# One fp32 product with the identity at the end of each step of an RWKV recurrence

## The chip, the cores and the metric

The kernel runs on one core of one Trainium2 chip. The metric is device time in microseconds (us) for one execution of the whole program. Engines are named as in the profile: PE is TensorE's matmuls, PEld its weight loads, DVE is VectorE, ACT is ScalarE, POOL is GpSimd, SP issues the DMAs. "L2283" is line 2283 of the kernel.

## What is computed

The program is two stacks of blocks over 512 tokens of width 1024. The first stack has two layers with feed-forward parts and a mixer; the mixer of its second (odd) layer holds an RWKV-7 recurrence of 8 heads with a 64x64 state, next to a gated linear attention. The second stack has attention layers and convolutional feed-forward parts. The change touches the recurrence alone:

```python
def step(state, inp):
    r_t, w_t, k_t, v_t, kk_t, a_t = inp
    sa = jnp.einsum('bhij,bhj->bhi', state, -kk_t)
    state = (state * w_t[:, :, None, :] + sa[..., None] * (kk_t * a_t)[:, :, None, :]
             + v_t[..., None] * k_t[:, :, None, :])
    return state, jnp.einsum('bhij,bhj->bhi', state, r_t)
...
_, y = lax.scan(step, init, (tm(r), tm(decay), tm(k), tm(v), tm(kk), tm(a)))
y = head_norm(jnp.moveaxis(y, 0, 1), ln_g, ln_b, RK_NORM_EPS)
bonus = (jnp.sum(r * k * r_k, -1, keepdims=True) * v).reshape(B, S, RK_WIDTH)
return (y + bonus) * g
```

## The kernel before, in words

The program is written engine by engine: each stage has one instruction list per engine, and semaphores order them. TensorE works off its list strictly in the order of the code. The large products are split into high and low fp32r parts (`linear`, L403 to L405); the mixers use plain fp32 products, and each of those shows as two matmul records in the profile.

The RWKV mixer runs in three stages, `rwkv_features`, `rwkv_solve` and `rwkv_chunks`. The first two end their TensorE list with `warm`, 16 and 27 products of a 128x128 identity with 512 columns of X into a bank that nobody reads (L413). `rwkv_chunks`, the stage that the change touches, works through the 512 tokens in four blocks of 128 (index b, 0 to 3), and each block in four steps of 32 tokens (index c). For each block TensorE's list is:

- `before(b)`: score products (L2201) and three groups of transposes (`turn`, L2230). For b above 0 this stands after the steps of block b-1, and is followed by `output(b-1)` (L2296, L2299, L2305). From b = 2 on the first transposes wait until VectorE has finished `gate` of block b-2 (product_ready, signalled by L2436), which it works on after the steps of block b-1.
- `front(b)`: one more group of transposes, the other score products, and three groups of products with the solved 32x32 triangles (L2249, L2254, L2260). ScalarE copies each result out (L2365).
- `steps(b)`: four steps. Each waits for the state of the step before (state_ready), multiplies it (L2272, 16 records of 64x32 by 64x64), adds the values' part into bank 4 (L2278, 16 records of 32x64 by 32x64), waits for VectorE's corrected values (h_ready, from L2467), adds their part into bank 4 (L2283, 16 records of the same size) and signals psum_ready. VectorE then adds the decayed state (prepared by GpSimd, L2402) and writes the next state (L2473).

In blocks 1 to 3 the first three steps end with one piece each of the norm and gate of the block before: `mean` (L2207, 128x128 by 128x512), `variance` (L2212, the same size) and `gates` (L2217, four products of 64x128 by 64x128). VectorE does its share of that (L2418, L2424, L2431, L2436) after its state updates in steps 0, 2 and 3. In block 0 the steps end with L2283.

Bank 1, into which the new product writes, holds score products before the steps and a result that ScalarE has copied out (L2365) before the first step begins; it is next written by `before(b+1)`. `warm` starts a new accumulation each time, and X is not written during the stage. After block 3 come `output(3)` and the first part of the mixer's output product (L403 to L405).

Of the kernel before, what the change touches and what calls it, by code (L numbers as in the profile page):

```python
# [264 lines left out]
def program(nc, t):  # L265
# [4 lines left out]
    with ctx:  # L270
# [138 lines left out]
        def warm(pe, b, n):  # L409


            for _ in range(n):
                pe.matmul(bank[b][:, :], const["identity"], X[:, 0, :], start=True, stop=True)  # L413
# [1748 lines left out]
        def rwkv_chunks(at, RK, KD, BI, BV, TT, last, strict, incl, lora):  # L2162
# [13 lines left out]
            def heads(h):  # L2176
                return slice(64 * (h // 4), 64 * (h // 4) + 64), h % 4
# [11 lines left out]
            def cells(h):  # L2189
                at = P * (h % 4) + 64 * (h // 4)  # L2190
                return slice(at, at + 64)

            with stage_block() as block:
                @block.tensor
                def _(pe):
# [69 lines left out]
                    def steps(b):  # L2265
                        for c in range(4):
                            g = 4 * b + c
                            p = slice(C * c, C * c + C)
                            pe.wait_ge(state_ready.sem, state_ready.at(g + 1))
                            for h in TURNS:  # L2270
                                f, k = heads(h)
                                mm = pe.matmul(bank[3 - 3 * (h // 4)][p, k * 64:k * 64 + 64], W1[f, k, p],  # L2272
                                               ST[f, g % 5, k * 64:k * 64 + 64], start=True, stop=True)
                            mm.then_inc(qk_ready.sem, 1)

                            for h in TURNS:
                                f, k = heads(h)
                                pe.matmul(bank[4][f, k * 64:k * 64 + 64], KT2[p, cells(h)], VT[p, cells(h)], start=k == 0,  # L2278
                                          stop=False, skip_group_check=True)
                            pe.wait_ge(h_ready.sem, h_ready.at(g + 1))  # L2280
                            for h in TURNS:
                                f, k = heads(h)
                                mm = pe.matmul(bank[4][f, k * 64:k * 64 + 64], BT[p, cells(h)], SA[p, cells(h)], start=False,  # L2283
                                               stop=True, skip_group_check=True)
                            mm.then_inc(psum_ready.sem, 1)
                            if b and c < 3:
                                (mean, variance, gates)[c](b - 1)

# [21 lines left out]
                    for b in range(NB):  # L2310
                        front(b)
                        steps(b)
                        if b + 1 < NB:
                            before(b + 1)
                        output(b)
# [1394 lines left out]
```

## Time and profile before

| what | value |
|---|---|
| runs | 3828.8, 3830.62, 3837.8 us; median 3830.62 us |
| profiled execution, its own time | 3830.64 us |
| its span (first to last instruction) | 3828.9 us |
| mean granted TensorE clock | 0.977 of full speed |
| PE busy | 3677.8 us (96% of the span) |
| DVE, ACT, POOL busy | 1727.6, 1363.4, 539.6 us (45%, 36%, 14%) |

The span runs from the first to the last instruction of the program; all times in the rows are microseconds from its start. A busy TensorE says little by itself, since a matmul takes about twice as long at half the granted clock and is as busy then. So the clock is read beside the busy time: PEclk is the granted share of 2.4 GHz, 1.00 or 0.50 at any moment and in between only as a mean. In a line of the timeline, records of the same kind that follow one another are merged; the number after "x" counts them, the first number is the start of the first one, the second the time until the end of the last, and the bracket gives how long the engine idled before and for whom.

### The profile page before, as it was taken

The page shows a single profiled execution, that of the slowest core. Times are in us where ns is not written, and L with a number is a line of the kernel's source. Part 1 is how long each engine was busy: PE and PEld are TensorE (multiplying, and loading weights), DVE is VectorE, ACT ScalarE, POOL GpSimd, SP SyncE. Part 2 cuts the span into 40 slices and gives each one's busy share as a digit, 9 for nine tenths or more (in the row PEclk, how much of TensorE's full clock was granted, in tenths as well). Part 3 has the DMA queues.
Part 4 walks back from the last instruction along what each step waited for, and adds up shares of the span by engine and source line. Part 5 has one row for each costly group of instructions (what it writes and reads, how often), then busy time and mean ns, then how long its engine had stood idle before and what let it go on. Part 6 is the DMA issues. An engine that isn't in the chain of part 4 may idle for free. (4 is left out here: it accounts for less than half of the span.)

```text
span 3828.9 us, 47743 instructions
## 1 busy us (share of the span) xinstructions
PE 3677.8 (96%) x19066; PEld 3030.7 (79%) x19066; DVE 1727.6 (45%) x2269; ACT 1363.4 (36%) x1883; POOL 539.6 (14%) x465
## 2 busy tenths in 40 slices
PE   8999988999999999889999999999999999999998
PEld 7888866888888888567888887777887887878877
DVE  2224565322422244754522354555663535556643
ACT  3223533322332243432422243445343323444432
POOL 2103003110311030021311210001110010020110
PEclk9999998999999999978999999999999999999999
DMA  3222211222222222000222233322222333232222
GB/s 143 99 88 89 97 63 55 78 98 90 97 97 91 93 97 88 30 23 4 87 98 92 95 120 113 108 88 78 99 92 86 129 107 102 80 118 77 90 90 84
DMA packets 64190, 340.19 MB, mean 89 GB/s; under 512 B 7200, under 2 KB 14768, under 8 KB 34992
## 3 DMA queue, kind: packets, MB, share of 16 engines
q1 hardware_dynamic: 64048, 338.19, 24.8%
q8 instruction: 102, 1.67, 0.2%
q14 instruction: 40, 0.33, 0.0%
HBM read 331.87 MB, written 6.29 MB: 88 GB/s over the span
## 5 line engine op out<-in xcount | busy, mean ns | idle before, releaser
L403 PE MATMUL bank<-x_hi,w_hi 128*128 128x512 f32 (+1 forms) x3328 | 1298.6, 390 | 42.2 <-POOL x_lo L595 9.9
L404 PE MATMUL bank<-x_lo,w_hi 128*128 128x512 f32 (+1 forms) x3328 | 1283.0, 386 | 0.0
L405 PE MATMUL bank<-x_hi,w_lo 128*128 128x512 f32 (+1 forms) x3328 | 1282.9, 385 | 0.0
L367 DVE TENSOR_TENSOR w_lo<-raw,w_hi 128x2048 fp32r<-128x2048 f32 (+2 forms) x309 | 651.4, 2109 | 862.2 <-ACT w_hi L362 847.6
L403 PEld LDWEIGHTS bank<-x_hi,w_hi 128*128 128x128 f32 x3328 | 630.8, 190 | 187.2 <-issue 34.1
L362 ACT ACTIVATE w_hi<-raw 128x2048 fp32r<-128x2048 f32 (+1 forms) x300 | 517.8, 1727 | 683.8 <-PE bank L405 681.8
L404 PEld LDWEIGHTS bank<-x_lo,w_hi 128*128 128x128 f32 x3328 | 631.1, 190 | 123.5 <-issue 1.7
L405 PEld LDWEIGHTS bank<-x_hi,w_lo 128*128 128x128 f32 x3328 | 630.1, 189 | 124.7
L403 PE MATMUL bank<-f_g_hi,w_hi 128*128 128x512 f32 (+1 forms) x792 | 292.5, 369 | 0.0
L405 PE MATMUL bank<-f_g_hi,w_lo 128*128 128x512 f32 (+1 forms) x792 | 289.5, 366 | 0.0
L404 PE MATMUL bank<-f_g_lo,w_hi 128*128 128x512 f32 (+1 forms) x792 | 289.5, 366 | 0.0
L907 DVE TENSOR_TENSOR f_prod<-f_silu,bank 128x512 f32<-128x512 f32 x88 | 60.5, 688 | 450.1 <-ACT f_silu L865 450.1
L865 ACT ACTIVATE f_silu<-bank 128x512 f32<-128x512 f32 x88 | 52.8, 599 | 574.8 <-PE bank L405 574.8
L946 POOL TENSOR_TENSOR f_g_lo<-f_prod,f_g_hi 128x512 f32 (+1 forms) x88 | 114.0, 1295 | 803.7 <-ACT f_g_hi L867 803.7
L403 PEld LDWEIGHTS bank<-f_g_hi,w_hi 128*128 128x128 f32 x792 | 149.4, 189 | 25.2 <-issue 1.0
L404 PEld LDWEIGHTS bank<-f_g_lo,w_hi 128*128 128x128 f32 x792 | 149.3, 189 | 25.2 <-issue 1.0
L405 PEld LDWEIGHTS bank<-f_g_hi,w_lo 128*128 128x128 f32 x792 | 149.3, 189 | 24.2
L403 PE MATMUL bank<-c_g_hi,w_hi 128*128 128x512 f32 (+1 forms) x396 | 147.1, 372 | 7.1 <-DVE w_lo L367 7.1
L405 PE MATMUL bank<-c_g_hi,w_lo 128*128 128x512 f32 (+1 forms) x396 | 146.0, 369 | 0.0
L404 PE MATMUL bank<-c_g_lo,w_hi 128*128 128x512 f32 (+1 forms) x396 | 145.9, 368 | 0.0
L3473 ACT ACTIVATE work<-bank,cols 128x512 f32<-128x512 f32 x88 | 63.7, 774 | 175.0 <-DVE bank L3524 175.0
L3581 POOL TENSOR_TENSOR c_g_lo<-work,c_g_hi 128x512 f32 (+1 forms) x44 | 56.9, 1295 | 483.9 <-ACT c_g_hi L3482 483.9
(456 smaller groups left out, 4261.7 us busy)
## 6 DMA issues: line engine op xcount, KB each, us to landing
raw<-in_weights SPq DMA_DIRECT2D x221, 1024.0 KB, 4.8
raw<-in_weights SPq DMA_DIRECT2D x96, 704.0 KB, 4.0
raw<-in_weights SPq DMA_DIRECT2D x8, 768.0 KB, 4.2
x_kept<-X SPq DMA_DIRECT2D x2, 2048.0 KB, 13.4
X<-x_kept SPq DMA_DIRECT2D x2, 2048.0 KB, 10.7
work<-in_rpb SPq DMA_DIRECT2D x12, 256.0 KB, 5.1
stats<-in_rpb SPq DMA_DIRECT2D x12, 256.0 KB, 5.3
X<-in_x SPq DMA_DIRECT2D x8, 256.0 KB, 5.1
```

Source lines behind the costliest of these rows:

```text
L362: act.activation(w_hi[:, s, 0:size], raw[:, s, 0:size], ACT.Copy).then_inc(hi_ready.sem, 1)
L367: dve.tensor_tensor(w_lo[:, s, 0:size], raw[:, s, 0:size], w_hi[:, s, 0:size].bitcast(F32), ALU.subtract).then_inc(lo_ready.sem, 1)
L403: pe.matmul(out, wh[:, w], hi(k), start=first and n == 0, stop=False, skip_group_check=not group)
L404: pe.matmul(out, wh[:, w], lo(k), start=False, stop=False, skip_group_check=not group)
L405: mm = pe.matmul(out, wl[:, w], hi(k), start=False, stop=last and n == len(kts) - 1, skip_group_check=not group)
L865: act.activation(silu[:, u, :], bank[2 * u][:, :], ACT.Silu).then_inc(act_ready.sem, 1)
L907: dve.tensor_tensor(prod[:, u, :], silu[:, u, :], bank[2 * u + 1][:, :], ALU.mult).then_inc(product_ready.sem, 1)
L946: pool.tensor_tensor(g_lo[:, j, :], prod[:, u, :], g_hi[:, j, :].bitcast(F32), ALU.subtract).then_inc(rest_ready.sem, 1)
L3473: act.activation(out[:, u, :], bank[2 * u + n][:, :], ACT.Identity, bias=ccol("conv_b_2", l * 2 * FT + off + j), scale=ccol("conv_w_2", (l ...
L3581: pool.tensor_tensor(g_lo[:, j, :], prod[:, u, :], g_hi[:, j, :].bitcast(F32), ALU.subtract).then_inc(rest_ready.sem, 1)
```

## The change

After the last of L2283's products of a step, one call of `warm` is added: one product of the identity with X's first 512 columns, into bank 1. It has no wait and gives no signal. It runs in all 16 steps. `warm` itself is unchanged.

```diff
                                 mm = pe.matmul(bank[4][f, k * 64:k * 64 + 64], BT[p, cells(h)], SA[p, cells(h)], start=False,
                                                stop=True, skip_group_check=True)
                             mm.then_inc(psum_ready.sem, 1)
+                            warm(pe, 1, 1)
                             if b and c < 3:
                                 (mean, variance, gates)[c](b - 1)
```

## Rows read from the trace of the kernel before

**Rows 1.** Granted TensorE clock in 40 equal slices of the span, from the page.

```profile
PEclk9999998999999999978999999999999999999999
```

**Rows 2.** Busy time and granted clock by window, cut where the clock changes.

```profile
core 0: us, PE busy (x) PEld busy (x) DVE busy (x) ACT busy (x) POOL busy (x), PEclk, DMA share, GB/s
1676.00:1678.60 2.60, 1.71 (x47) 1.48 (x48) 0.82 (x2) 2.24 (x2) 0.00 (x0) 1.00 0.01 3
1678.70:1695.60 16.90, 15.32 (x189) 13.29 (x186) 6.65 (x16) 1.79 (x3) 2.86 (x6) 0.50 0.01 2
...
1709.40:1729.80 20.40, 19.98 (x197) 15.16 (x197) 9.74 (x25) 3.17 (x5) 3.12 (x4) 0.50 0.05 21
1729.90:1753.70 23.80, 21.45 (x362) 17.72 (x364) 9.65 (x21) 6.68 (x11) 5.50 (x13) 1.00 0.01 2
1753.80:1760.50 6.70, 6.15 (x56) 5.26 (x53) 5.30 (x13) 1.55 (x3) 1.65 (x2) 0.50 0.01 2
...
1784.50:1791.20 6.70, 6.33 (x82) 5.69 (x78) 2.77 (x8) 0.63 (x1) 1.26 (x1) 0.50 0.00 1
```

**Rows 3.** TensorE's timeline in block 0: start us, us, engine line op.

```profile
1676.50 0.64 PE L2272 MATMUL bank<-odd_arena 64*32 64x64 f32 x16 [0.69 <-ACT odd_arena L2365]
...
1678.14 0.73 PE L2283 MATMUL bank<-odd_arena 32*64 32x64 f32 x16 [0.39 <-DVE odd_arena L2467]
1679.39 1.07 PE L2272 MATMUL bank<-odd_arena 64*32 64x64 f32 x16 [0.52 <-DVE odd_arena L2473]
...
1682.96 1.07 PE L2272 MATMUL bank<-odd_arena 64*32 64x64 f32 x16 [0.53 <-DVE odd_arena L2473]
...
1689.52 2.08 PE L2201 MATMUL bank<-odd_arena 64*128 64x128 f32 x16
```

**Rows 4.** TensorE's timeline in block 1.

```profile
1707.90 0.64 PE L2272 MATMUL bank<-odd_arena 64*32 64x64 f32 x16 [0.69 <-ACT odd_arena L2365]
...
1709.46 1.11 PE L2283 MATMUL bank<-odd_arena 32*64 32x64 f32 x16 [0.30 <-DVE odd_arena L2467]
1710.50 2.08 PE L2207 MATMUL bank<-odd_arena,mixer_consts 128*128 128x512 f32 x2
1712.51 1.07 PE L2272 MATMUL bank<-odd_arena 64*32 64x64 f32 x16
...
1717.48 1.07 PE L2272 MATMUL bank<-odd_arena 64*32 64x64 f32 x16
...
1722.46 1.06 PE L2272 MATMUL bank<-odd_arena 64*32 64x64 f32 x16
```

**Rows 5.** TensorE's timeline in block 2, and the wait behind its last step.

```profile
1743.23 0.64 PE L2272 MATMUL bank<-odd_arena 64*32 64x64 f32 x16 [0.69 <-ACT odd_arena L2365]
...
1746.46 0.64 PE L2272 MATMUL bank<-odd_arena 64*32 64x64 f32 x16
...
1749.76 0.64 PE L2272 MATMUL bank<-odd_arena 64*32 64x64 f32 x16
...
1752.95 0.64 PE L2272 MATMUL bank<-odd_arena 64*32 64x64 f32 x16
...
1758.17 2.76 PE L2230 MATMUL bank<-consts,odd_arena 128*128 128x128 f32 x12 [0.36 <-DVE odd_arena L2436]
```

**Rows 6.** Weight loads of the older warming products, one for each half product.

```profile
1598.19 0.33 PEld L413 LDWEIGHTS bank<-X,consts 128*128 128x128 f32 x1 [0.52 <-issue]
1599.04 0.33 PEld L413 LDWEIGHTS bank<-X,consts 128*128 128x128 f32 x1 [0.52 <-issue]
...
1600.44 0.19 PEld L413 LDWEIGHTS bank<-X,consts 128*128 128x128 f32 x1 [0.24 <-issue]
1600.87 0.19 PEld L413 LDWEIGHTS bank<-X,consts 128*128 128x128 f32 x1 [0.24 <-issue]
```

**Rows 7.** TensorE's timeline behind the last step of block 3.

```profile
1785.17 1.12 PE L2283 MATMUL bank<-odd_arena 32*64 32x64 f32 x16 [0.37 <-DVE odd_arena L2467]
...
1792.45 0.50 PE L403 MATMUL bank<-x_hi,w_hi 128*128 128x512 f32 x1
```

## The prediction

> **What bounds the kernel now.** I read the granted clock over the whole span first [rows 1]: TensorE is at full speed nearly everywhere, and one stretch, just before the middle, shows 7 and 8 tenths. That is the odd layer's RWKV mixer. The reader is to see that this stretch, and no other, is the one in which the change acts. I then cut it into windows at the moments where the clock changes [rows 2]. There are two levels only, 1.00 (2.4 GHz) and 0.50 (1.2 GHz). From the first recurrence step at 1676.50 to the end of the last block at 1792.45, 115.95 us, the clock is low four times: 16.9, 20.4, 6.7 and 6.7 us, 51 us together. In all of them PE is busy over 90% of the time (15.32 of 16.90, 19.98 of 20.40): this chain is bound by TensorE and by the hand-over from TensorE to VectorE and back, and a low clock makes most of it slower.
>
> Last I read the steps in order of time. A step is three groups of small matmuls, L2272, L2278 and L2283; VectorE's L2467 stands between L2272 and L2283, and its state update L2473 between L2283 and the next L2272. In block 0 nothing else stands at the end of a step, and at the low clock one step takes 1682.96 - 1679.39 = 3.57 us [rows 3]. In blocks 1 to 3 a product of the earlier block's norm (L2207, L2212) or gate (L2217) already stands there. L2207 and L2212 are 128x128 by 128x512 in fp32, the very form of the added product, so their steps say what the first such product costs. At the low clock the step is 1717.48 - 1712.51 = 4.97 us [rows 4], at the full clock 3.23 and 3.30 us, and 3.19 us with the gate product [rows 5].
>
> What comes before a fall? In block 0 the clock falls at 1678.6, after L2272 and L2278 of the first step alone; in block 1 at 1709.3, at the same place of the first step. In blocks 2 and 3 the clock stays full through the two steps that hold a 128x512 product, and falls at 1753.7 and 1784.4, after the step that holds the gate product (64 rows of the array instead of 128) and has no such product [rows 2, 5]. So a full product in a step holds the clock where it is full. It does not bring it back: block 1 has two of them in the 20.4 us of low clock [rows 2, 4]. Products one behind another do: the older warming products of L413 start 0.85 us apart for each half at 1599, and 0.43 us apart from 1600.44 on [rows 6].
>
> **The change, part by part.** Sixteen fp32 products are added on TensorE, one to a step, behind L2283 and ahead of the norm product, with no wait of their own. Each is two matmul records. From the spacing of L413 [rows 6] one product occupies PE for 2 x 0.43 = 0.86 us at the full clock and 2 x 0.85 = 1.70 us at the low one. There is no DMA, and nothing on another engine. It writes bank 1, which nobody reads during the steps.
>
> What covers it? The idle time while VectorE updates the state. In block 0 from L2283's start to the next L2272 it is 1.25 us at the full clock [rows 3], and L2272 at 1679.39 had waited 0.52 us. Blocks 1 to 3 have already spent that cover on the norm product: L2272 there shows no wait [rows 4, 5], so the whole price is on the path.
>
> Block 0. The first product cannot start before L2283 at 1678.14 is through, and by then the clock is low. So it meets the low level, as L2207 does in block 1. Step 0: from L2283 to the next L2272 takes 1712.51 - 1709.46 = 3.05 us [rows 4] instead of 1679.39 - 1678.14 = 1.25 us [rows 3]: +1.8. Steps 1 and 2: 4.97 instead of 3.57 us, +1.4 each. Step 3: L2201 follows at once (1689.52) and PE stays busy, so +1.7. Sum +6.3 us, if the clock returns in the transposes and outputs after the steps, as it does now.
>
> Block 1. Three steps take 1722.46 - 1707.90 = 14.56 us now, mostly low. At the full clock, block 2's three steps take 1752.95 - 1743.23 = 9.72 us, and 3 x 0.86 = 2.58 more makes 12.30: a gain of 2.26 us. From 1722.46 to the return of the clock at 1729.8 another 7.3 us are low; VectorE sets most of their time, and I take 1.3 us as an estimate of what the full clock saves there: -3.6 us. But the first fall, before the first product, stays. After it two products stand back to back, 3.4 us of dense work at the low clock, and such work brought the clock back at 1600 [rows 6]. I charge one product pair and its L2283 at the low level instead of the full one, +2.1 us. Taken: -1.5 us; ends -3.6 and, all low, 3 x 1.70 + 1.3 (step 3, priced under block 2) = +6.4 us.
>
> Block 2. Its steps are at the full clock now: +2.58 us. Step 3's product is free at the full clock: behind it TensorE waits at L2230 for VectorE's L2436 in any case (0.36 us at 1758.17, with L2201 at the low clock [rows 5]; longer when TensorE is faster). If the low stretch at the end stays, 1.70 less that wait, 1.3 us, is on the path. I take +2.6, ends +1.4 (low stretch gone) and +3.9; all low it would be about +11.3.
>
> Block 3. +2.58 us in three steps; step 3's product has no cover, since the block's outputs follow: 0.86 to 1.70 us. Against it, the 1792.45 - 1785.17 = 7.28 us after the last L2283 [rows 7] are nearly all low, and would be some 2.8 us shorter at the full clock. So +0.7 if it holds and +4.3 if not; I take +2.6.
>
> Sum: 6.3 - 1.5 + 2.6 + 2.6 = +10.0 us. The profiled execution took 3830.64 us (span 3828.9 and 1.7 us around it), as good as the median of the three runs, 3830.62. Forecast **3840.6 us**, 0.26% slower. About 0.3% (11.5 us) is what a measurement of this kernel can tell from no change, so the forecast lies just inside it. With one block or two at their better or worse ends it reaches from 3835 to 3848.
>
> By itself: the Trainium skill, "TensorE: Matmul & The Clock Gate", section "Why this matters for your kernels", asks only that no long idle gaps stand between bursts of matmuls. By it steps with waits of half a microsecond need no filler, and the product would be pure cost, as in rival B. The trace does not agree: the waits in block 0 are 0.39 to 0.53 us [rows 3], and the clock is at 0.50 there [rows 2].
>
> **Rivals.**
> A, not slower: the products hold the full clock in all four blocks. The place that decides is the first step of blocks 0 and 1, ahead of the first product; if the clock survives it, everything follows. Where the moments of a fall lie against the steps may differ from run to run (three runs of one kernel spread by 9 us). Block 0 would then win some 3 us of its 16.9 low ones and pay 0.86 at its end and nearly nothing in the steps, -2.4; with -3.6, +1.4 and +0.7 the sum is -3.9: 3826.7 us. Against it: the fall at 1678.6 comes before any added instruction has run.
> B, the clock does not answer: every stretch keeps the level it has now, and the product only costs. 6.3 + 6.4 + 3.9 + 4.3 = 20.9: 3851.5 us. For it: block 1's products did not bring the clock back. Against it: they did hold it in blocks 2 and 3.
> C, the longer steps keep the clock low throughout: blocks 2 and 3 then run three steps of 14.56 + 5.1 = 19.7 instead of 9.72 us. 6.3 + 6.4 + 11.3 + 11.7 = +35.7: 3866 us. Against it: the same two blocks hold the full clock now with half as many products.
> D, no effect: the product goes into the waits of TensorE, or costs and gains cancel, 3830.6 us. Only block 0 has such waits at all.
>
> **How the numbers follow.** Forecast 0.50, A 0.14, B 0.22, C 0.07, D 0.07. The forecast's own range lies on both sides of 3842.1: 0.28 of it counts as no change, 0.22 as slower. A gives 0.04 faster (if other low stretches go as well) and 0.10 the same; D the same; B and C slower. Faster 0.04, same 0.45, slower 0.51. The range leaves out C, and the outer parts of A and of B: 3828 to 3855 us.
>
> **What would show it.** In the windows by granted clock, low time in block 0 that is as long as now or longer, with steps near 4.97 us, shows its term right. Blocks 1 to 3 should show steps near 4.1 us at full clock with two products each, and in block 1 a low stretch much shorter than 20.4 us. TensorE's wait for L2436 should still stand, or step 3's product is not covered. The forecast is wrong if block 0 stays full (then A), if block 1 is low to its end (B), or if steps of 6.7 us appear in blocks 2 or 3 (C).

## The result, and the profile after

The changed kernel takes 3837.64 us, the kernel before 3830.44 us (medians of 12 runs each): a ratio of 1.0017, 95% interval 1.0009 to 1.0025. One of the changed kernel's twelve runs took 4754.48 us at a mean granted clock of 0.721, against 0.977 to 0.981 in the others; the ratio leaves it out, and without it the median is 3837.57 us. The changed kernel is slower by 7.2 us, more than its interval and less than the 0.3% that the forecast counted as no change. The forecast was 3840.6 us, in a range of 3828 to 3855.

First the page of the changed kernel: span, busy PE and the granted clock in 40 slices.

```profile
span 3836.0 us, 47807 instructions
...
PE 3687.0 (96%) x19098; PEld 3026.1 (79%) x19098; DVE 1727.5 (45%) x2269; ACT 1363.5 (36%) x1883; POOL 540.1 (14%) x465
...
PEclk9999998999999999889999999999999999999999
```

32 matmul records more than before are 16 products of two records. The slices that showed 7 and 8 tenths [rows 1] show 8 and 8; the 8 in the seventh slice stands in both kernels and lies outside the change. So the clock did rise; the time rose as well.

The windows of the changed kernel, cut where its clock changes (columns as in [rows 2]):

```profile
1678.30:1709.50 31.20, 28.00 (x457) 21.99 (x458) 13.15 (x26) 6.92 (x10) 5.35 (x12) 1.00 0.09 35
1709.60:1712.90 3.30, 3.30 (x12) 1.09 (x12) 0.40 (x2) 0.00 (x0) 0.62 (x1) 0.50 0.00 0
...
1723.30:1726.60 3.30, 3.30 (x16) 1.80 (x17) 3.16 (x10) 0.63 (x1) 0.39 (x1) 0.50 0.00 0
...
1743.80:1747.00 3.20, 3.20 (x10) 1.26 (x6) 0.42 (x1) 0.00 (x0) 0.62 (x1) 0.50 0.02 5
...
1777.90:1781.20 3.30, 3.30 (x12) 1.05 (x12) 0.36 (x2) 0.00 (x0) 0.62 (x1) 0.50 0.00 0
...
1791.50:1794.80 3.30, 3.30 (x16) 1.80 (x18) 2.16 (x6) 0.63 (x1) 0.28 (x1) 0.50 0.00 0
```

Where the kernel before was low for 16.9, 20.4, 6.7 and 6.7 us, this one is low five times for 3.3 us, 17 us instead of 51. Block 0 is at the full clock throughout. TensorE's timeline of the changed kernel, in parts of blocks 0, 1 and 2 and at the end of block 3:

```profile
1678.22 0.64 PE L2272 MATMUL bank<-odd_arena 64*32 64x64 f32 x16 [0.69 <-ACT odd_arena L2366]
...
1679.87 0.68 PE L2283 MATMUL bank<-odd_arena 32*64 32x64 f32 x16 [0.40 <-DVE odd_arena L2468]
1680.48 1.12 PE L413 MATMUL bank<-X,consts 128*128 128x512 f32 x2
1681.53 0.64 PE L2272 MATMUL bank<-odd_arena 64*32 64x64 f32 x16
...
1706.99 0.64 PE L2272 MATMUL bank<-odd_arena 64*32 64x64 f32 x16 [0.69 <-ACT odd_arena L2366]
...
1709.15 1.70 PE L413 MATMUL bank<-X,consts 128*128 128x512 f32 x2
1710.64 1.91 PE L2207 MATMUL bank<-odd_arena,mixer_consts 128*128 128x512 f32 x2
1712.49 0.85 PE L2272 MATMUL bank<-odd_arena 64*32 64x64 f32 x16
...
1716.72 0.64 PE L2272 MATMUL bank<-odd_arena 64*32 64x64 f32 x16
...
1760.42 1.09 PE L2230 MATMUL bank<-consts,odd_arena 128*128 128x128 f32 x8 [0.22 <-DVE odd_arena L2437]
...
1797.97 0.50 PE L403 MATMUL bank<-x_hi,w_hi 128*128 128x512 f32 x1
```

The first product starts at 1680.48 at the full clock, and the step takes 1681.53 - 1678.22 = 3.31 us. In block 1 the step behind the low stretch takes 1716.72 - 1712.49 = 4.23 us. In block 2 TensorE still waits for VectorE (0.22 us) behind the last product, which is therefore free.

From the first L2272 to L403 the chain takes 1797.97 - 1678.22 = 119.75 us, 3.8 us more than the 115.95 of before. The other 3.3 us of the span's 7.1 lie outside: the first step starts 1.7 us later, and 1.6 us more come behind. A second profile of the kernel before (below) has its first step at 1674.71, so a shift of this size is found between executions of one kernel.

The table has, for every profile taken, the time from the first L2272 to L403, its four blocks (from a block's first L2272 to the next one's), all from TensorE's timeline, and the low time in it from the windows. The last column holds medians from several chips, on which the kernel before had medians of 3830.44 to 3832.81 us, so small differences between rows are read from the ratios given with the experiments, each against the kernel before on its own chip.

| kernel | first L2272 to L403 | blocks 0, 1, 2, 3 | low, us | time, us (runs) |
|---|---|---|---|---|
| before | 115.95 | 31.41, 35.33, 30.49, 18.73 | 51.2 | 3830.44 (12) |
| before, again | 111.63 | 30.44, 30.77, 30.75, 19.67 | 35.9 | 3827.37 (1) |
| the change | 119.74 | 28.76, 34.73, 33.56, 22.69 | 17.1 | 3837.64 (12) |
| the change, again | 119.74 | 28.77, 34.73, 33.56, 22.68 | 17.1 | 3838.52 (1) |
| the change, third | 119.75 | 28.77, 34.74, 33.56, 22.68 | 17.1 | 3838.39 (1) |
| product of 32 rows | 145.42 | 35.13, 39.87, 41.02, 29.39 | 85.3 | 3861.59 (4) |
| block 0 alone | 111.25 | 28.76, 31.98, 30.86, 19.66 | 25.5 | 3834.05 (11) |
| change + front | 112.14 | 28.77, 31.91, 31.91, 19.55 | 0 | 3830.04 (11) |
| change, shifted | 121.14 | 30.16, 34.73, 33.58, 22.67 | 20.5 | 3845.34 (4) |
| shifted, again | 116.74 | 30.10, 31.91, 33.54, 21.20 | 10.2 | 3833.32 (1) |
| front alone | 111.46 | 30.35, 30.72, 30.73, 19.66 | 35.9 | 3830.50 (10) |
| placed | 102.96 | 27.07, 29.77, 29.77, 16.35 | 0 | 3819.35 (9) |
| placed less front | 111.81 | 27.07, 29.76, 37.31, 17.67 | 23.9 | 3830.11 (10) |

### The profile page after: what moved, and what is told of

It reads as the page before. It is cut to its first block and busy times, and to the rows that moved or that the text cites. A ratio compares the mean times of both kernels' runs of the same rounds, so it can differ in the third digit from the quotient of the medians.

```text
span 3836.0 us, 47807 instructions
## 1 busy us (share of the span) xinstructions
PE 3687.0 (96%) x19098; PEld 3026.1 (79%) x19098; DVE 1727.5 (45%) x2269; ACT 1363.5 (36%) x1883; POOL 540.1 (14%) x465
## 5 line engine op out<-in xcount | busy, mean ns | idle before, releaser
L403 PE MATMUL bank<-x_hi,w_hi 128*128 128x512 f32 (+1 forms) x3328 | 1298.7, 390 | 42.8 <-POOL x_lo L595 9.9
L403 PEld LDWEIGHTS bank<-x_hi,w_hi 128*128 128x128 f32 x3328 | 631.2, 190 | 187.7 <-issue 34.7
L403 PE MATMUL bank<-f_g_hi,w_hi 128*128 128x512 f32 (+1 forms) x792 | 292.5, 369 | 0.0
L403 PEld LDWEIGHTS bank<-f_g_hi,w_hi 128*128 128x128 f32 x792 | 149.4, 189 | 25.3 <-issue 1.0
L403 PE MATMUL bank<-c_g_hi,w_hi 128*128 128x512 f32 (+1 forms) x396 | 147.1, 371 | 7.1 <-DVE w_lo L367 7.1
```

What stands on the lines that cost most here:

```text
L403: pe.matmul(out, wh[:, w], hi(k), start=first and n == 0, stop=False, skip_group_check=not group)
```

## The experiments

**Does the kind of work matter, or only that TensorE is busy?** The product keeps its 512 columns and takes 32 rows:

```diff
-                            warm(pe, 1, 1)
+                            pe.matmul(bank[1][:, :], const["identity"][0:32, :], X[0:32, 0, :], start=True, stop=True)
```

> The added product uses 32 rows of the array instead of 128 and the same 512 columns, so it keeps TensorE as long as before, but works a quarter of the array. Theory 1 (the clock is held by how much of the array works, not by TensorE being busy): the clock falls in the steps of every block and does not come back before the transposes; steps of 4.97 us in block 0 and up to 6.7 us in the others; 75 to 84 us of low clock between the first step and the end of block 3, total 3850 to 3862 us. Rival (any product of this length holds the clock): 17 us of low clock and 3837.6 us, as with the change.

3861.59 us, a ratio to the kernel before of 1.0083 (1.0067 to 1.0098). TensorE's timeline of this kernel in block 0:

```profile
1678.07 1.12 PE L2286 MATMUL bank<-X,consts 32*128 32x512 f32 x2
...
1681.66 2.07 PE L2286 MATMUL bank<-X,consts 32*128 32x512 f32 x2
1683.66 1.06 PE L2272 MATMUL bank<-odd_arena 64*32 64x64 f32 x16
```

and two of its windows, in blocks 2 and 3:

```profile
1754.90:1778.70 23.80, 23.80 (x188) 15.83 (x188) 11.08 (x25) 3.70 (x6) 3.47 (x4) 0.50 0.00 1
1795.90:1819.70 23.80, 23.80 (x209) 15.93 (x210) 7.39 (x19) 2.58 (x4) 2.55 (x3) 0.50 0.00 1
```

The product takes as long as the full one (1.12 us at the full clock in both), and the clock falls in the second step; it is low for 85.3 us in all. In the two windows TensorE is busy for every one of 23.8 us at half the clock. So being busy does not hold the clock: of two products that take equally long, the one on 128 rows leaves 17.1 us low and the one on 32 rows 85.3. The expectation had the low time a little short (75 to 84 us) and no return of the clock before the transposes; in block 1 it did return once, from 1717.4 to 1720.8, behind the full product L2207. The Trainium skill ("TensorE: Matmul & The Clock Gate", section "Why this matters for your kernels") asks for no long idle gaps; by that alone these windows would be at the full clock, and the trace does not agree.

**Is block 0 safe in every execution?** The change twice more, and the kernel before once more.

> The change once more, unaltered, to see in another execution where the clock falls against the steps. Theory 1 (the moments at which the clock can fall lie differently against the steps in each execution): block 0, from its first L2272 to block 1's first, takes either some 28.8 us with no low clock in its steps, or 35 to 38 us with a low stretch that begins before the first product and lasts to the end of its steps. Total 3832 to 3845 us. Theory 2 (the added products keep block 0 at the full clock in every execution): 28.8 us again.

> The change a third time, for one more execution with a profile. Theory 1: block 0 at 28.8 us with the full clock, if its first step lies about 9.6 us behind the last rise, or 30 to 38 us with a fall at 1 to 2.3 us behind the first L2272, if it lies about 8 us behind; blocks 1 to 3 with one or two low stretches of 3.4 us each. 3833 to 3845 us. Rival: block 0 at 28.8 us wherever it lies.

> The kernel before, unaltered, for a second profile of it. Theory 1: the first step lies 9.6 us behind the last rise of the clock, as in three of the four profiles with the change, or 8.1 us as in the first profile; the clock falls in block 0 all the same, at 1 to 4.5 us behind the first L2272, since no step has a product there; low clock of 35 to 55 us in the recurrence, block 0 at 30 to 31.5 us. Rival (block 0 keeps the full clock without products where it lies well): no low clock in block 0, some 26 us.

The three profiles of the change agree in every block to 0.01 us, block 0 at 28.8 us. Both theories of the first two expectations allow that. The kernel before does not repeat its first profile: its windows in the second one, and the start of its first step, are

```profile
1665.20:1674.70 9.50, 8.19 (x91) 7.30 (x89) 3.26 (x6) 3.72 (x8) 4.27 (x12) 1.00 0.05 17
1674.80:1678.70 3.90, 2.98 (x80) 2.49 (x80) 1.70 (x5) 1.66 (x1) 0.62 (x1) 1.00 0.01 2
1678.90:1692.40 13.50, 12.29 (x142) 10.59 (x144) 5.59 (x14) 1.31 (x3) 1.31 (x3) 0.50 0.00 1
1692.50:1716.30 23.80, 21.28 (x368) 17.57 (x364) 10.84 (x21) 5.89 (x10) 5.20 (x12) 1.00 0.13 46
1716.40:1723.10 6.70, 6.15 (x46) 5.11 (x48) 5.30 (x12) 1.83 (x3) 1.46 (x1) 0.50 0.00 0
```

```profile
1674.71 0.64 PE L2272 MATMUL bank<-odd_arena 64*32 64x64 f32 x16 [0.69 <-ACT odd_arena L2365]
...
1677.56 0.64 PE L2272 MATMUL bank<-odd_arena 64*32 64x64 f32 x16 [0.53 <-DVE odd_arena L2473]
```

Block 0's fall comes after the first step (4.1 us behind the first L2272 instead of 2.1), and block 1 keeps the full clock until after its gate step: 30.77 us instead of 35.33. What differs is where the first step lies behind the last rise of the clock. Here are the windows between that rise and the first step, of the first profile of the kernel before and of the change:

```profile
1668.50:1676.40 7.90, 7.31 (x84) 6.64 (x82) 2.48 (x4) 2.83 (x6) 3.48 (x9) 1.00 0.01 2
```

```profile
1668.70:1678.20 9.50, 8.17 (x90) 7.30 (x88) 3.27 (x6) 3.71 (x8) 4.30 (x12) 1.00 0.07 27
```

From the rise to the first L2272 that is 8.1 us in the first profile of before, and 9.5 to 9.6 us in its second and in all three of the change. So the forecast rests on a place that no other profile here shows, and the three profiles of the change all test one and the same other place.

**Then move the steps.** Two products more, some 7 us ahead of the first step of block 0, put the first step later behind the rise:

```diff
                         pe.wait_ge(masked.sem, masked.at(3 * b + 1))
                         pe.wait_ge(vt_ready.sem, vt_ready.at(4 * b + 4))
+                        if b == 0:
+                            warm(pe, 1, 2)
```

> The change, with two products more in block 0 ahead of its L2249, some 7 us before the first step, so that every step starts about 1.9 us later against the last rise of the clock (9.6 us behind it in the profile of the change, 8.1 us in that of the kernel before). Theory 1 (whether the clock falls in block 0's first step is decided by where that step lies behind the last rise, and the change met a good place): with the first step 11 to 12 us behind the rise the clock falls ahead of the first added product, block 0's steps run low at about 5 us each and block 0 takes 36 to 38 us; total 3843 to 3849 us. Rival (the products hold block 0 wherever it lies): block 0's steps as before at 3.2 us, 1.9 us more in all, 3839 to 3840 us.

> The shifted change a second time: its four runs were 3839.6, 3840.3, 3850.4 and 3852.7 us, and the profile belongs to one of the shorter ones. Theory 1 (a low stretch that begins ahead of the first product lasts for one stretch of 3.4 us or for the whole of block 0's steps, according to where the product lies in it): block 0 at 30.2 us and about 3840 us, or at 36 to 38 us and 3847 to 3853 us. Rival (the longer runs have their loss elsewhere): a total above 3847 us with block 0 at 30.2 us.

The windows of the first of them:

```profile
1667.90:1679.20 11.30, 9.94 (x95) 8.12 (x93) 3.40 (x6) 3.78 (x8) 4.44 (x12) 1.00 0.05 22
1679.30:1681.40 2.10, 1.70 (x48) 1.48 (x48) 0.82 (x2) 1.73 (x1) 0.00 (x0) 1.00 0.01 4
1681.50:1684.80 3.30, 3.30 (x26) 1.58 (x24) 0.56 (x2) 0.00 (x0) 0.62 (x1) 0.50 0.00 0
```

and its timeline around the fall:

```profile
1681.55 2.08 PE L413 MATMUL bank<-X,consts 128*128 128x512 f32 x2
1683.55 1.07 PE L2274 MATMUL bank<-odd_arena 64*32 64x64 f32 x16
...
1687.14 0.64 PE L2274 MATMUL bank<-odd_arena 64*32 64x64 f32 x16
```

The first half of the expectation came true: 11.4 us behind the rise, the clock falls just ahead of the first added product, as the forecast had it. The second half did not: it returned after 3.3 us, and block 0 took 30.2 us and not 36 to 38. The second profile shows the same block 0 (30.1 us), but at 3833.32 us its total is below both branches of its expectation: block 1 keeps the full clock there, without any product ahead of its first step (31.91 us instead of 34.73), and only 10.2 us are low. In the four runs of the first one the median is 3845.34 us (ratio 1.0041, 1.0026 to 1.0057), with two of four runs near 3840 and two above 3850; neither of the two profiles caught one of the longer ones, so where those lose their time stays open.

**One block alone.** `warm` runs under `if b == 0`.

> The product stands in block 0's four steps alone. Theory 1 (the clock holds in some executions and not in others): block 0 takes 28.8 us or 35 to 38 us, blocks 1 to 3 are as in the kernel before (about 35.3, 30.5 and 18.7 us); on the mean 3831 to 3836 us. Rival (the forecast's term: the first fall always comes ahead of the first product): block 0 at 37 to 38 us in the profile and 3836 to 3838 us on the mean.

3834.05 us, ratio 1.0005 (0.9996 to 1.0014). Block 0 again takes 28.76 us, as expected of the better case; blocks 2 and 3 (30.86 and 19.66 us) are as in the second profile of the kernel before, and block 1 (31.98 us) lies between its two. The gain in block 0 does not reach the whole: no difference can be measured.

**What the falls in blocks 1 to 3 need.** In the change the clock falls at 1709.6, 1743.7 and 1777.8: between 0.3 us before and 0.5 us after the start of the first product of blocks 1, 2 and 3 (1709.15, 1744.01 and 1777.45). What stands ahead of it is the stretch from L2260 on, in which TensorE waits 0.69 us for ScalarE. Two more falls come at the last products of blocks 1 and 3 (1723.2 and 1791.5). A half product is put into that wait, beside the change:

```diff
+                        pe.wait_ge(u_ready.sem, u_ready.at(3 * b + 2))
+                        pe.matmul(bank[1][:, 0:256], const["identity"], X[:, 0, 0:256], start=True, stop=True)
                         pe.wait_ge(u_ready.sem, u_ready.at(3 * b + 3))
```

> The change, and one product more in each block, of 256 columns, placed ahead of the first step while TensorE waits for ScalarE's copy of U1 (0.69 us idle). Theory 1 (in blocks 1 to 3 the clock falls because the stretch before the first added product is too quiet): the falls at the start of the steps are gone, under 7 us of low clock remain between the first step and the end of block 3, and what stays of the change is its price at the full clock: 3826 to 3831 us. Rival (the clock does not answer to this): four products more, 0 to 0.4 us each, 3837.6 to 3839 us.

3830.04 us; ratio to the kernel before 0.9995 (0.9986 to 1.0004). Its windows, by block:

```profile
1674.80:1703.50 28.70, 26.32 (x410) 20.39 (x410) 12.17 (x23) 6.96 (x10) 5.35 (x12) 1.00 0.03 5
1703.50:1735.40 31.90, 29.23 (x422) 22.15 (x422) 14.75 (x32) 7.83 (x13) 6.97 (x13) 1.00 0.08 31
1735.40:1767.30 31.90, 29.23 (x422) 22.15 (x422) 14.74 (x32) 7.83 (x13) 4.10 (x5) 1.00 0.01 2
1767.30:1786.90 19.60, 18.35 (x309) 12.84 (x309) 8.56 (x22) 2.58 (x4) 3.17 (x4) 1.00 0.01 2
```

and the starts of block 2's four steps, from TensorE's timeline:

```profile
1735.43 0.64 PE L2274 MATMUL bank<-odd_arena 64*32 64x64 f32 x16 [0.20 <-ACT odd_arena L2368]
...
1739.51 0.64 PE L2274 MATMUL bank<-odd_arena 64*32 64x64 f32 x16
...
1743.67 0.64 PE L2274 MATMUL bank<-odd_arena 64*32 64x64 f32 x16
...
1747.92 0.64 PE L2274 MATMUL bank<-odd_arena 64*32 64x64 f32 x16
```

There is no low clock left, and with four products more the ratio is lower than that of the change, 1.0017. A lucky place is not the reason: block 1's first step lies 38.4 us behind the last rise in both kernels (1706.99 against a rise at 1668.6, 1703.52 against 1665.1), and the clock falls in it in the change and not here. What remains, 112.14 us, is the chain with the price of the products and no loss by the clock.

By itself the half product changes nothing that can be measured:

> Only the product of 256 columns ahead of each block's first step, none in the steps. Theory 1: it costs nothing and moves the fall to a later step; blocks 1 to 3 hold the full clock until the step with the gate product, block 0 (whose steps hold nothing) loses it after one or two steps; 25 to 40 us of low clock, 107 to 112 us from the first step to the end of block 3, 3823 to 3829 us. Rival (the steps themselves must hold products): 51 us of low clock as in the kernel before, 3831 to 3832 us.

3830.50 us, ratio 0.9997 (0.9987 to 1.0006), outside the expected total. The profile is as the theory expected it (35.9 us of low clock, 111.46 us, blocks 1 to 3 full until after the gate step), but the second profile of the kernel before shows the same 35.9 us and the same falls without any product. So no effect of the product is shown here; a product ahead of the steps does not carry the clock through them, and a fall at the first step of blocks 1 to 3, which it could have prevented, is not there in that profile of before either.

**Products only where TensorE waits.** With the steps' products cut down to about what the waits cover (the front product stays; the lines are shown against the kernel with the front product):

```diff
-                            warm(pe, 1, 1)
+                            n = 384 if b == 0 and c < 3 else 512 if b in (1, 2) and c == 3 else 256 if b and c == 2 else 0
+                            if n:
+                                pe.matmul(bank[1][:, 0:n], const["identity"], X[:, 0, 0:n], start=True, stop=True)
```

> The products placed where TensorE waits in any case, instead of at the end of every step: 256 columns ahead of each block's first step, 384 columns in block 0's first three steps, 512 columns after the last step of blocks 1 and 2 (behind it TensorE waits for VectorE's L2436), 256 columns beside the gate product in step 2 of blocks 1 to 3, none elsewhere. Theory 1 (the clock needs a product in each quiet stretch, and each costs only what sticks out of a wait): under 7 us of low clock in the recurrence, 101 to 105 us from the first step to the end of block 3 instead of 116, total 3816 to 3823 us. Rival (less product, less clock): 25 to 50 us of low clock and 3828 to 3836 us.

3819.35 us, ratio 0.9968 (0.9958 to 0.9978): faster than both. Its windows by block, and TensorE's timeline at the start and the end of block 1's steps:

```profile
1680.40:1707.40 27.00, 24.63 (x408) 20.10 (x408) 12.19 (x23) 6.97 (x10) 5.35 (x12) 1.00 0.02 7
1707.40:1737.20 29.80, 27.09 (x418) 21.39 (x418) 14.74 (x32) 7.84 (x13) 6.97 (x13) 1.00 0.08 32
1737.20:1767.00 29.80, 27.12 (x420) 21.42 (x421) 14.74 (x32) 7.84 (x13) 4.10 (x5) 1.00 0.01 2
1767.00:1783.30 16.30, 15.09 (x302) 11.74 (x302) 8.56 (x22) 2.58 (x4) 2.64 (x4) 1.00 0.01 4
```

```profile
1706.59 0.65 PE L2263 MATMUL bank<-X,consts 128*128 128x256 f32 x2
1707.44 0.64 PE L2274 MATMUL bank<-odd_arena 64*32 64x64 f32 x16 [0.20 <-ACT odd_arena L2370]
...
1719.90 1.12 PE L2290 MATMUL bank<-X,consts 128*128 128x512 f32 x2
1720.95 1.16 PE L2201 MATMUL bank<-odd_arena 64*128 64x128 f32 x16
1722.34 1.09 PE L2230 MATMUL bank<-consts,odd_arena 128*128 128x128 f32 x8 [0.22 <-DVE odd_arena L2441]
```

The wait for ScalarE shrinks from 0.69 to 0.20 us and is not used up, so the front product is free; so is the one at 1719.90, since TensorE still waits 0.22 us behind it. Not every product is: the one beside the gate product makes that step 3.83 us instead of 3.19 (1717.78 - 1713.95), and block 0's first three steps take 3.09, 2.95 and 2.95 us, against 2.85 for the one step without a product that a profile shows at the full clock. Without the front products the same set is not enough:

> The placed products without the ones ahead of each block's first step. Theory 1 (every quiet stretch needs its own product): the clock can fall again between L2260 and the first product, and blocks 1 to 3, which have no full product to spare in their steps, are then low for longer; 25 to 55 us of low clock, 110 to 122 us from the first step to the end of block 3, 3826 to 3838 us. Rival (the products at the ends of blocks 1 and 2 and beside the gate do the work): under 7 us of low clock and 3817 to 3821 us, as with all of them.

3830.11 us, ratio 0.9998 (0.9989 to 1.0008). Its windows:

```profile
1677.50:1736.00 58.50, 52.14 (x858) 42.21 (x860) 27.66 (x57) 14.79 (x23) 12.32 (x25) 1.00 0.05 20
1736.10:1756.50 20.40, 20.40 (x192) 14.01 (x186) 9.07 (x24) 2.58 (x4) 2.46 (x4) 0.50 0.01 2
```

Blocks 0 and 1 hold, then block 2 falls at its first step (L2272 at 1734.28, the fall at 1736.1) and runs low to the end of its steps; block 3 falls at its first step too, for 3.4 us. In the placed version block 2's first step lies equally far behind the last rise (66.5 us in both: 1737.20 and a rise at 1670.7, 1734.28 and 1667.8), and there the clock does not fall. So leaving this one kind of stretch open costs as much as all the other products gain, though not in every block: block 1 held without its front product.

## Why the prediction was right or wrong

The time, its direction and the range held, and in part by luck. The likeliest case did not hold as it was written: its four blocks were to add 10.0 us and added 3.8, with block 0 missed by 9 us one way and blocks 1 to 3 by 2.7 together the other way. Of the profiles' difference of 7.1 us the other 3.3 lie outside the recurrence, where nothing was forecast.

- **Price of a product.** Right. At the full clock a step that already held a norm product takes 4.08 and 4.16 us in the kernel with the front product, against 3.23 and 3.30 [rows 5]: 0.85 and 0.86 us. Beside the gate product it is 4.25 - 3.19 = 1.06 us, 0.2 more than charged; at the end of block 3 it is 1.05 us at the full clock (7.06 us from the last L2272 to L403, against 6.01 in the placed version), in the lower part of the range of 0.86 to 1.70. In the change itself the clock falls at that last product (1791.5).
- **Block 0, +6.3 us.** This step failed. The forecast said that the first product comes after the fall "and by then the clock is low"; in the change's three profiles the clock does not fall there, and block 0 takes 28.76 instead of 31.41 us, -2.65. Against the second profile of the kernel before, 30.44 us, it is -1.7. That is rival A's case for this block (-2.4 there; its own "some 3 us" less 0.86 would be -2.1), and the forecast's own sign of being wrong; A as a whole did not follow, since blocks 1 to 3 fell. The reason is not a wrong price but, as far as is known, a single profile: its first step lay 8.1 us behind the last rise, the change's three 9.5 to 9.6, and rival A had named that the moments of a fall may lie differently. Where the steps were moved to 11.4 us the fall did come ahead of the first product, but even then the products brought the clock back in 3.3 us, which the forecast, from block 1's two norm products (a full product "does not bring it back"), had ruled out for block 0.
- **Block 1, -1.5 us.** -0.6 against the profile that was read; mechanism right in the main, a fall at the first product (0.4 us into it, not before it) and a return with two products back to back. Against the second profile of the kernel before it is +4.0, since block 1 there had little to win.
- **Blocks 2 and 3, +2.6 us each.** +3.07 and +3.96 (+2.81 and +3.02 against the second profile of before). The cover by VectorE behind block 2's last step stood, as forecast, and its low stretch at the end went; block 3's shrank from 6.7 to 3.3 us. What was left out is a fall of 3.3 us at the first step of both blocks, where the kernel before had none in either profile: with products in every step, the stretch ahead of the first one became the place of the falls.
- **Rival B** (the clock does not answer) fell: 51 us of low clock became 17. **Rival C** needed a filler that works less of the array; with 32 rows it came close, at 3861.59 us.

The account at the full clock, from the kernel with the front product: 2.77 us in the first three steps of each of blocks 1 to 3 (0.85 + 0.86 + 1.06), 8.3 us; 1.05 at the end of block 3, and 1.06 at that of block 0 (19.14 us from its last L2272 to the next block's, against 18.08 in the placed version); about 1.1 us in block 0's steps (3.31, 3.16 and 3.16 against 2.85 in the second profile of before). Together 11.5 us, so the chain without products and without low clock is an estimated 100.6 us. The placed version gives the same: 102.96 us less 0.4 in block 0's steps and three times 0.64 beside the gate products. The kernel before lost 11 to 15 us to the clock (111.63 and 115.95); the change pays 11.5 and still loses 7.6 (119.74 - 112.14). The difference is +3.8 or +8.1 us, according to which profile of the kernel before one takes, and the medians say 7.2. So the gain was there and was spent on its price: most products stand where no wait covers them, and the one quiet stretch that decides was left open.

Shown by runs: the price; that the rows of the array at work, and not the busy time, make the difference for the clock; that a product ahead of the first step takes away the falls of blocks 1 to 3, in two pairs of kernels, in each of which the first fall and the step that does without it lie equally far behind the rise. Not shown: that without it a fall must come. Block 1 kept the clock without it in the second profile of the shifted change and in the placed version less front, so the place has a part there as well. Argued only: that the place behind the last rise decides block 0. With the first step 8.1 and 11.4 us behind the rise the clock falls at about the place where the first product stands or would stand; with 9.6 us, and with 6.4 us in the kernel with products in block 0 alone, it does not. So it is not simply a matter of a longer or shorter distance, and what exactly decides stays open. The moved version bears out the fall but not its length.

## What to carry to other kernels

A filler that holds TensorE's clock pays best where TensorE waits anyway: size it to the wait, put one into every stretch that is quiet, and check by windows of granted clock that none is left. Choose it by how much of the array it works, not by how long it keeps the engine busy. And before counting on the clock in one profile, take a second one: here two profiles of one kernel differed by 4.3 us in this chain.

## What had not been expected

A product on 32 rows takes as long as one on 128 and makes the kernel 0.8% slower, with TensorE busy for all of 23.8 us at 0.50. And four products more, of 256 columns, took the change's 17 us of low clock to none, while the same four alone left 35.9 us.
